# Filter data loaded before the second expert layer's chosen weights

**Profile.** One profiled execution on the slowest core, in us unless ns is written; L12 is line 12 of the kernel. 1 busy time (PEld: TensorE's weight loads), 2 busy tenths in 40 slices (PEclk: granted clock), 3 DMA queues, 4 the chain that ended last, 5 costly groups with the idle time before them and its releaser, 6 DMA issues.

```text
span 1719.6 us, 24703 instructions
## 1 busy us (share of the span) xinstructions
PE 1657.9 (96%) x9901; PEld 1021.0 (59%) x9901; DVE 760.7 (44%) x1509; ACT 335.2 (19%) x762; POOL 44.7 (3%) x88
## 2 busy tenths in 40 slices
PE   7999999999999999999999999999999999999998
PEld 3886654454444446888956544544444477778884
DVE  1659432222222224986774222233323265736864
ACT  1111310101000003562123100011111125310221
POOL 0100000000000000010000000000000000000000
PEclk9999999999999999999999999999999999999999
DMA  9978799999999998896366999999999977424421
GB/s 401 380 271 345 327 424 424 424 424 424 425 425 424 426 425 338 303 367 251 146 273 286 424 423 425 422 424 423 423 423 423 411 294 288 160 99 147 147 80 51
DMA packets 82315, 576.88 MB, mean 335 GB/s; under 512 B 9185, under 2 KB 11489, under 8 KB 13072
## 3 DMA queue, kind: packets, MB, share of 16 engines
q1 hardware_dynamic: 70992, 494.74, 69.8%
q0 software_dynamic: 11200, 80.46, 12.1%
HBM read 574.11 MB, written 1.06 MB: 334 GB/s over the span
## 4 chain that ended last, share of the span: by engine, by line
PE 72%; DMA 16%; SPq 5%; DVE 4%; ACT 2%; issue 1%; DVEq 0%; ACTq 0%
PE ps L340 69%; DMA slab<-in_moe_gu 7%; SPq L1641 4%; DMA wbuf<-in_moe_gu 3%; DMA cst<-in_moe_gu 3%; PE ps L344 2%; DMA wbuf<-in_ev_in 1%; ACT slab L347 1%; DMA xT<-in_moe_gu 1%; DVE hma L567 1%; SPq L1663 1%; PE ps L465 0%; DVE gds L788 0%; DVE hma L352 0%; DMA wbuf<-in_ada 0%
## 5 line engine op out<-in xcount | busy, mean ns | idle before, releaser
L340 PE MATMUL ps<-slab 128*128 128x128 f32 (+5 forms) x3648 | 558.3, 341 | 10.4 <-DMA slab<-in_moe_gu 5.4
L340 PEld LDWEIGHTS ps<-slab 128*128 128x128 f32 (+3 forms) x3648 | 351.3, 166 | 181.7 <-issue 163.7
L340 PE MATMUL ps<-hma,wbuf 128*128 128x256 f32 (+2 forms) x1552 | 342.6, 380 | 4.4 <-DVE hma L352 3.4
L340 PE MATMUL ps<-wbuf,slab 128*32 128x512 f32 (+3 forms) x1168 | 314.2, 605 | 9.6 <-DMA wbuf<-in_moe_gu 8.8
L340 PEld LDWEIGHTS ps<-hma,wbuf 128*128 128x128 f32 (+1 forms) x1552 | 284.8, 190 | 51.3 <-issue 8.9
L347 ACT ACTIVATE slab<-ps 128x256 f32<-128x256 f32 (+6 forms) x129 | 56.3, 444 | 823.8 <-PE ps L340 815.7
L340 PEld LDWEIGHTS ps<-wbuf,slab 128*32 128x32 f32 (+2 forms) x1168 | 99.8, 135 | 158.9 <-issue 140.6
L2100 DVE TENSOR_TENSOR slab<-ps,slab 128x256 f32<-128x256 f32 x44 | 18.7, 425 | 327.2 <-ACT slab L347 327.2
L567 DVE SCALAR_TENSOR_TENSOR hma<-wbuf,cs,hma 128x1024 f32<-128x1024 f32 x102 | 130.9, 1283 | 12.5 <-DMA wbuf<-in_ada 8.5
L340 PE MATMUL ps<-cst,slab 128*32 128x512 f32 (+6 forms) x564 | 129.1, 495 | 5.9 <-DMA cst<-in_moe_gu 5.9
L340 PE MATMUL ps<-wbuf,cst 128*64 128x512 f32 (+2 forms) x460 | 104.2, 595 | 0.9 <-DMA wbuf<-in_moe_gu 0.9
(11 more groups left out here) (316 smaller groups left out, 1421.9 us busy)
## 6 DMA issues: line engine op xcount, KB each, us to landing
wbuf<-in_moe_gu SPq DMA_DIRECT2D x125, 1024.0 KB, 21.0
wbuf<-in_ada POOLq DMA_DIRECT2D x60, 1024.0 KB, 7.1
wbuf<-in_moe_d SPq DMA_DIRECT2D x50, 1024.0 KB, 26.3
cst<-in_moe_gu SPq DMA_DIRECT2D x48, 1024.0 KB, 21.0
slab<-in_moe_gu SPq DMA_DIRECT2D x43, 1024.0 KB, 24.5
slab<-in_moe_d SPq DMA_DIRECT2D x31, 1024.0 KB, 20.7
wbuf<-in_od_in SPq DMA_DIRECT2D x30, 1024.0 KB, 6.4
wbuf<-in_ev_in SPq DMA_DIRECT2D x22, 1024.0 KB, 9.2
```

The lines of the kernel that those rows point to most:

```text
L340: return e.matmul(o, lhsT, rhs, start=start, stop=stop, skip_group_check=skip)
```

**Timings so far.**

| what | value |
|---|---|
| median of 3 runs | 1722.47 us (1722.41 to 1723.14) |
| profiled execution, its own time | 1721.51 us |
| its span | 1719.6 us |
| TensorE busy | 1657.9 us, 96% |
| VectorE, ScalarE busy | 760.7, 335.2 us |
| granted TensorE clock, mean | 0.993 |
| chain that ended last | PE 72%, DMA 16%, SPq 5%, DVE 4% |
| transfers of 1 MiB issued by SyncE from 915.27 to 947.75 us | 17 |
| the same from 957.09 to 965.63 us | 10 |

**Task.**

```python
# each expert layer: shared expert plus 6 of 64 chosen per token
hb = silu(xb @ w_gate[e]) * (xb @ w_up[e]);  yb = (hb @ w_down[e]) * rw
# hyena filters
hdn = sin(fr * (emb @ w1 + b1));  hdn = sin(fr * (hdn @ w2 + b2))
h = (hdn @ w3).reshape(L, HY_ORDER, 2, HY_WIDTH) * decay
h = h / (sum(abs(h)) + EPS)
kf = rfft(kfull, n=2 * L)
```

**Change tried.**

`f_dec` and `f_emb` go to place 16 (`wbuf[:, 6]`) instead of place 13, `f_dc` and `f_w3` stay in place 12. Places 12 and 16 leave the list of places for expert weights of layer 1. Place 13 takes weights to the end once it is free. The four loads wait for `ada_sum` 15 and `ada_col` 15. The load of `a_v` into place 16 waits for the last product with `f_dec`.

```diff
--- before.py
+++ after.py
@@ -1596,7 +1596,7 @@
                 t.then_inc(*P.up(*key, 0))
 
         CTX_PLACES, ctx_after = (7, 9), {}
-        FILTER_PLACES, FILTER_FROM = (12, 13, 6, 10, 8, 19, 11), 10
+        FILTER_PLACES, FILTER_FROM = (6, 10, 8, 19, 11), 10
 
 
         def moe_sp(e, l, own, opening):
@@ -1669,7 +1669,7 @@
 
         y_hd = S(7, 2048)[:, 0:1280].rearrange("p (a n) -> p a n", a=5)
         f_w3, f_dc = hma[:, 2, 0:1536], pair(hma[:, 2, 1536:1792])
-        f_dec, f_emb = hma[:, 0, 0:1536], hma[0:33, 0, 1536:1792]
+        f_dec, f_emb = wbuf[:, 6, 0:1536], wbuf[0:33, 6, 1536:1792]
         f_abs = [S(7, 2048)[:, 1280:1792], S(2, 2048)[:, 1536:2048]]
         f_ab, f_row = S(2, 1536), S(7, 384)
         f_k = [x.rearrange("p (q m n) -> p q m n", q=2, m=2) for x in (flat(wP[:, :, :]), wbuf[:, 7, :], misc)]
@@ -1720,12 +1720,12 @@
                 c0, n = at[name]
                 return late[:, c0:c0 + n]
 
-            e.wait_ge(*on("used", ctx_after.get(12)))
+            e.wait_ge(*on("ada_sum", 15, 7))
+            e.dma_start(f_dec, columns("dec")).then_inc(*G.arrive("f_d", "f_dec"))
+            e.dma_start(f_emb, columns("emb")[0:33, :]).then_inc(*G.arrive("f_b", "f_emb"))
+            e.wait_ge(*on("ada_col", 15))
             e.dma_start(f_dc, pair(columns("dc"))[:, :, 0:128]).then_inc(*G.arrive("f_a", "f_dc"))
-            e.wait_ge(*on("m_su", 1, 1))
-            e.dma_start(f_emb, columns("emb")[0:33, :]).then_inc(*G.arrive("f_b", "f_emb"))
             e.dma_start(f_w3, A["hy_w3_2"]).then_inc(*G.arrive("f_c", "w3"))
-            e.dma_start(f_dec, columns("dec")).then_inc(*G.arrive("f_d", "f_dec"))
 
         def ahead_pe(e, l, q, half):
             for x in AHEAD.get((q, half), ()) if l == 1 else ():
@@ -2910,6 +2910,8 @@
         def attn_sp(e):
             for s, key in ((3, ("a_k",)), (16, ("a_v",))):
                 slots.ids, slots.i = [s], 0
+                if s == 16:
+                    e.wait_ge(*on("y_fd", 11))
                 load(e, key, A["ev_in2"][A_UNITS.index(key)])
             slots.ids, slots.i = list(range(NS)), 0
             for key in A_ORDER:
@@ -3582,7 +3584,7 @@
             moe_sp(e, 1, ((19, None), (15, None), (17, None), (14, None), (11, ("d_acc", 11))),
                    ((6, ("d_va", 1, 1)), (10, ("d_va", 1, 1)), (9, ("d_o", 1, 1)), (7, ("d_mix", 3)), (8, ("d_mix", 3)),
                     (("out", 0), None), (("out", 1), None), (4, ("ada_sum", 15, 7)), (5, ("ada_sum", 15, 7)),
-                    (("out", 2), None), (("out", 3), None), (12, ("ada_col", 15)), (16, ("ada_sum", 15, 7))))
+                    (("out", 2), None), (("out", 3), None)))
             attn_sp(e)
             hyena_sp(e)
```

**Effect.** The edit hardly moved the run time (+0.21%).

| kernel | median us | runs |
|---|---|---|
| before | 1721.80 | 16 (1719.66 to 1723.51) |
| changed | 1725.66 | 16 (1722.70 to 1727.24) |

The ratio is 1.0021, 95% interval 1.0015 to 1.0027: the change makes the kernel 3.6 us slower (2.6 to 4.6, the ratio times 1721.8). The two profiled executions differ by a little more, 4.4 us of span (1719.6 and 1724.0), so they can be laid beside each other.

A forecast was written before the change was run, and what follows sets the result against it. The prediction took the saturated DMA engines to bound the second expert layer: 4.9 us lost less 4.1 us saved is 0.8 us later, passed on undiminished, giving 1723.3 us, range 1719.3 to 1726.3.

The forecast's parts named there:

- The expert layer ends with its bytes: Second expert layer: DMA engines saturated from about 916 us (1.01, 423 GB/s), so the layer ends when its bytes have come.
- Saving: 1.74 MB out of the saturated stretch, 4.1 us: Filter data moves from 1088 to 1100 us to the nearly empty 900 to 910 us, saving 4.1 us.
- Cost: two places, a hole of 4.9 us: Fifteen weight transfers instead of 17 before 957.09 us; engines idle until then, two transfers remain: 4.9 us.
- From block 10 on both kernels have 13 places, so nothing else changes.: Second expert layer from block 10: equal places in both kernels, so no further effect on time.
- TensorE starves earlier, about 1070 instead of 1110 us: Second expert layer: TensorE starves some blocks earlier, around 1070 instead of 1110 us, but still ends with the data.
- The other side, 1718.4 us, if the holes do not open: Places come free earlier than counted before 957 us, no hole opens, 4.1 us gained whole; chance of faster 0.17.

**Why the prediction was right in its sum of bytes and short by a wait.**

The forecast was 1723.3 us, 0.8 us over the 1722.47 known then, with 4.9 us lost and 4.1 us saved, in a range from 1719.3 to 1726.3 us. The changed kernel takes 1725.66 us, which lies in the range, and is 3.6 us slower (2.6 to 4.6) than before. The direction came out as forecast, but not for the reason given. With the wait that the forecast missed taken away, the changed kernel is no slower than the one before (ratio 0.9995, 0.9987 to 1.0004), though the edit that does it also lets one load go out earlier than before. So the direction was mostly luck.

**Main cause.** The loss has two parts that the saving does not cover. Two places fewer for weights open holes in the transfers at 930 to 960 us, stretches in which the DMA engines are not kept full. And the new turn in which the places are given out makes one load, that of the attention layer's context, wait 19.3 us for place 7 in the SyncE queue; the weights of the last block stand behind it, and a third hole opens at 1340 us (291 GB/s for 424). Below, the layer is the time from the issue of the first chosen weight to a piece of matmuls just behind the expert layer, from one profile of each kernel. With the two places kept from the weights, but the filter data loaded at 1100 us and place 7 kept from block 20's weights so that the context need not wait, the layer took 4.52 us longer, with a ratio of 1.0021. Loading the data early gives back 4.37 us of it. The net of the two is 0.15 us and a ratio of 0.9995. So the measured slowdown is what the context's wait adds: put alone into the kernel before, it gave a ratio of 1.0019 (1.0009 to 1.0029), with 2.40 us in the layer. The changed kernel loses 2.13 us in the layer and 1.69 us in a later piece of matmuls that ran at a lower clock.

**The expert layer ends with its bytes.** This held. The DMA share is 1.01 from 960 to 1340 us in both kernels, at 421 to 425 GB/s, in the one with holes before it as in the one without, so nothing is made up there. With the places kept and the data late, 1.91 MB fewer were moved from 920 to 960 us, 4.5 us at that rate, and the layer ended 4.52 us later, although TensorE works without a break for more than 100 us after the holes. By the Trainium skill, DMA: Bandwidth & Descriptors, section "Where 436 GB/s comes from", the path into on-chip memory carries at most 435 GB/s. The 424 measured here are close under it, and the trace agrees. The same section has loads from the device's memory bound near 358 GB/s; this one core measured 424, and the measurement decides.

**Saving: 1.74 MB out of the saturated stretch, 4.1 us.** This held in the layer: 4.37 us between the two kernels in which place 7 comes free earlier, 4.91 between the two in which the context waits. By the measured times it is less sure: the first pair differs by 4.5 us, the second by 1.7. The loads were on another engine's queue and still took their full time from the weights. The Trainium skill, DMA: Bandwidth & Descriptors, section "Issuing engines are not separate DMA queues", says that transfers started from any engine run on the same 16 DMA engines. The trace agrees, with these 4.4 us for 1.74 MB.

**Cost: two places, a hole of 4.9 us.** The total held nearly, 4.52 us, but not the way to it. The forecast saw one hole, before 957 us, when the next places come free; that one was worth 2.0 us (0.84 MB). Another of 2.4 us (1.03 MB) opened near 938 us, since the SyncE queue has no free place from 929 to 938.06 us. The forecast's own times don't give 4.9 us either: fifteen transfers out by 954 to 956 us and the next place at 957.09 leave 1 to 3 us. It took the 4.9 from the two transfers that remain (at 423 GB/s they are 5.0), and that the two holes add up to about that much is partly luck.

**"From block 10 on both kernels have 13 places, so nothing else changes."** This is the step that failed. The number is right and the conclusion is not. The same number of places, given out in another turn, put later weights into place 7, and one load that is not an expert weight waits for that very place. The forecast counted places, and did not follow which weights each held last. By the code, place 7's last weights were those of block 19, and in the changed kernel those of block 20, so the context goes out at 1344.45 us instead of 1336.79. This was worth 2.0 us in the layer (2.13 in the changed kernel, 0.15 with place 7 free earlier), or 2.4 where the wait alone was put into the kernel before.

**TensorE starves earlier, about 1070 instead of 1110 us.** It starved earlier, but not by as much: its first wait for a weight, 1.0 us, ends at 1094.58 us in the changed kernel.

**The other side, 1718.4 us, if the holes do not open.** They opened: the DMA share was 0.80 and 0.85 at 930 and 950 us, for 1.02 and 1.01 before.

**Not in the forecast: TensorE's clock.** The 84 matmuls of the attention layer, 21.95 us before, took 23.64 us in the changed kernel, in the kernel before with only the context's wait made longer, and in the changed kernel with only the filter data loaded late; in the two with place 7 free earlier they took 21.95. So they were slow in each of the three profiles that have the hole at 1340 us and in none of the three that lack it. Whether that is a link or a coincidence of six single profiles stays open. In all six, TensorE was busy for 3.7 to 3.9 of the 5 us just before.

**What to carry to other kernels.**

Where a stream of transfers fills the DMA engines to the end of a stage, judge a change by two things: the bytes that it takes out of the full stretch, and the holes that it opens. Here a hole counted in full, though TensorE was busy for another 100 us after it. When buffers are given out in turn by a program, adding one or keeping one back re-deals all that follow: list which data each buffer holds last, and look above all for a load in the same queue that waits for one named buffer, since everything issued after it waits too.

**What the runs showed that was not expected.**

The clock makes single differences of a few microseconds hard to read. The granted clock over 5 us at the start of the same 84 matmuls was 0.66 in the changed kernel and 1.00 before, for the same work after nearly the same idle time (TensorE busy 3.83 and 3.87 of the 5 us ahead):

```profile
1459.10:1464.10 5.00, 3.83 (x19) 2.64 (x18) 4.79 (x11) 4.91 (x8) 0.00 (x0) 1.00 0.66 233
1464.10:1469.10 5.00, 5.00 (x15) 3.68 (x16) 4.93 (x8) 0.61 (x2) 0.53 (x1) 0.66 0.75 279
```

```profile
1456.44:1461.44 5.00, 3.87 (x19) 2.68 (x17) 4.79 (x11) 4.91 (x8) 0.00 (x0) 1.00 0.61 231
1461.44:1466.44 5.00, 5.00 (x23) 3.98 (x24) 4.93 (x8) 0.66 (x2) 0.53 (x1) 1.00 0.72 264
```

The first pair is the changed kernel, the second the kernel before; the second row of each is the start of the 84 matmuls, and the granted clock is the third number from the end. The clock has two levels, 1.2 and 2.4 GHz; 0.66 over 5 us is a part of them at the lower one, and cost 1.69 us. Such a piece is worth nearly half of the whole measured difference. The nine runs of the changed kernel with the filter data loaded late lie in two groups some 3.5 us apart, and the profile of the upper group has two such pieces.
